# A scheduler's cost model with measured durations and a clock, and two wide f32 matmuls for 24 narrow ones, in a hybrid retention/SSD layer

### What is the reference?

```python
h = x * (1 + sc1) + sh1
q, k, v, g, z, xbc, dt_raw = jnp.split(h @ p['w_in'], IN_SPLITS, axis=-1)
o_ret = silu(g) * rms_norm(bidir_scan(q, k, v, v, lg_f, lg_b, ...))          # 4 heads
xs, bm, cm = split(silu(depthwise_conv(xbc)))
dt_f = softplus(dt_raw + dt_bias_fwd); la_f = dt_f * -exp(a_log_fwd)         # and backward
y = bidir_scan(cm, bm, xs * dt_f, xs * dt_b, la_f, la_b, ...) + d_skip * xs   # 8 heads
o_ssd = rms_norm(y * silu(z)) * ssd_norm_w
x = layer_norm(ALPHA * x + g1 * (concat([o_ret, o_ssd]) @ w_out))
h2 = x * (1 + sc2) + sh2
x = layer_norm(ALPHA * x + g2 * ((silu(h2 @ w_gate) * (h2 @ w_up)) @ w_down))
```

### What does the change do?

The scheduler's estimates are replaced. Durations have other constants, latency and occupancy are told apart, transfers depend on the length of their rows, and VectorE is slowed while GpSimd is busy. TensorE's clock is modelled: a matmul's time grows by its stream time when little streamed in the window before. A new rule picks a wide matmul before a narrow one when the recent stream is low. And the token sums go over all blocks in one matmul each.

```diff
     def op(self, eng, fn, reads, writes, cost, table=None, slow=False):
+        o.occ = {PE: cost, ACT: max(cost - 0.115, 0.09), DVE: max(cost - 0.088, 0.07), POOL: max(cost - 0.05, 0.05), SP: cost}[eng]
+        o.cost = cost + 0.165 if eng == PE else cost
...
     def dma(...):
-        o.cost = 2.5 + nbytes / 290e3
+        o.cost = 3.5 + dma_time(nbytes, rowb)
...
+def dma_time(nbytes, rowb):
+    return max(nbytes / rowb * (0.022 + rowb / 27100.0) / 15.5, nbytes / 340e3)
...
+    def full_clock(self, t):
+        w = int(t / CLKWIN + self.phase)
+        return self.stream.get(w - 1, 0.0) >= 0.33 * CLKWIN
...
+    def place(self, o):
...
+            if o.slow and self.pool_busy > st:
+                extra = 0.45 * o.cost
+            if e == PE:
+                if not self.full_clock(st):
+                    extra += o.stream
...
+    def run(self, key):
...
+            elif e == PE and a[0][2].stream < 0.03 and self.recent * math.exp(-(t - self.recent_t) / 2.0) < 0.6:
+                for ent in sorted(a)[:200]:
+                    if ent[2].stream > 0.05 and ent[0] < a[0][0] + 60.0:
+                        pick = ent
+                        break
...
     def mm(out, lhsT, rhs, start, stop):
-        c = max(0.027, 0.004 + n_ * 0.000414) * (4.0 if rhs.dtype == F32 else 1.0)
+        c = max(0.027, 0.004 + n_ * 0.000414) if rhs.dtype != F32 else max(0.27, 0.1 + n_ * 0.00167)
+        o.stream = n_ / 2400.0 * (2.0 if rhs.dtype == F32 else 1.0)
...
     def vcost(eng, out, ins):
-            return 0.07 + n_ * 0.00225
-        if n_ <= 16:
-            return 0.12
+            return 0.08 + n_ * 0.00222
...
+        if n_ <= 16:
+            return 0.2
...
-    for b in range(NTT):
-        mm(PS(7, 16, b * 16), utri_f[:], LA[:, b, :], True, True)
-        mm(PS(7, 16, 192 + b * 16), ones_f[:], LA[:, b, :], True, True)
+    LAf = LA.rearrange("p b d -> p (b d)")
+    mm(PS(7, 192), utri_f[:], LAf, True, True)
+    mm(PS(7, 192, 192), ones_f[:], LAf, True, True)
```

More of the change, by code:

```diff
@@ L34 @@
     __slots__ = ("idx", "eng", "fn", "is_dma", "dsem", "dval", "deps", "inc", "cval", "cost", "fin", "npend", "succ", "start",
-                 "aps", "table", "prio", "nbytes", "out")
+                 "aps", "table", "prio", "nbytes", "out", "occ", "slow", "rowb", "stream")
     def __init__(self, idx, eng, fn, is_dma):
@@ L41, in __init__ @@
         self.start, self.aps, self.table, self.prio, self.nbytes, self.out = 0.0, None, None, 0.0, 0, False
+        self.occ, self.slow, self.rowb, self.stream = 0.3, False, 4096, 0.0
 class Prog:
@@ L128, in _record, with op @@
         op.deps = sorted(deps, key=lambda o: o.idx)
-    def op(self, eng, fn, reads, writes, cost, table=None):
+    def op(self, eng, fn, reads, writes, cost, table=None, slow=False):
         o = Op(len(self.ops), eng, fn, False)
-        o.cost, o.table, o.prio = cost, table, self.prio
+        o.occ = {PE: cost, ACT: max(cost - 0.115, 0.09), DVE: max(cost - 0.088, 0.07), POOL: max(cost - 0.05, 0.05), SP: cost}[eng]
+        o.cost = cost + 0.165 if eng == PE else cost
+        o.table, o.prio, o.slow = table, self.prio, slow
         self.ops.append(o)
@@ L135, in op, with dma @@
         return o
-    def dma(self, eng, fn, semkey, reads, writes, nbytes, is_output=False, after=()):
+    def dma(self, eng, fn, semkey, reads, writes, nbytes, is_output=False, after=(), rowb=4096):
         o = Op(len(self.ops), eng, fn, True)
         o.nbytes, o.prio = nbytes, self.prio
-        o.cost = 2.5 + nbytes / 290e3
+        o.rowb = rowb
+        o.cost = 3.5 + dma_time(nbytes, rowb)
         ent = self.dma_sems.setdefault(semkey, [None, 0])
@@ L166, in schedule @@
                 d.succ.append(o)
[L168 to L175, removed]
         bl = [0.0] * len(ops)
         for o in reversed(ops):
-            m = 0.0
+            m = o.cost
             for s_ in o.succ:
-                v = bl[s_.idx] + lat(o, s_)
+                v = bl[s_.idx] + edge(o, s_)
@@ L182, in schedule @@
                 if v > m:
                     m = v
-            bl[o.idx] = o.cost + m
+            bl[o.idx] = m
         pr = [bl[o.idx] + o.prio for o in ops]
[L186 to L258, removed]
@@ L259, in schedule @@
-        self.est_total = max(o.fin for o in ops)
-        return order
+        return Sim(ops).run(lambda o: -pr[o.idx])
     def emit(self, stack):
@@ L265, in emit @@
         self.order = order
+        self.est_total = max(o.fin for o in self.ops)
         esem = {e: stack.enter_context(nc.semaphore("c_" + e)) for e in ENGS}
@@ L347, with edge @@
 TABWAIT = 6.0
+CLKWIN = 3.4133
+def dma_time(nbytes, rowb):
+    return max(nbytes / rowb * (0.022 + rowb / 27100.0) / 15.5, nbytes / 340e3)
+def edge(d, o):
+    if d.is_dma:
+        return d.cost
+    if d.eng == o.eng:
+        if o.eng == PE and not o.is_dma:
+            return d.occ
+        return d.cost if o.eng != PE else d.occ
+    if o.is_dma:
+        return d.cost + (0.6 if o.eng == POOL else 0.13)
+    if o.eng == PE:
+        return d.cost + 0.15
+    if o.eng == POOL:
+        return d.cost + (0.2 if d.eng == ACT else 0.14)
+    return d.cost + 0.1
@@ new lines, with __init__, note_stream, start_of @@
+class Sim:
+    def __init__(self, ops):
+        self.ops = ops
+        self.npend = [len(o.deps) for o in ops]
+        self.ready = [0.0] * len(ops)
+        self.t = {e: 0.0 for e in ENGS}
+        self.order = {e: [] for e in ENGS}
+        self.table = "S"
+        self.loads = 0
+        self.pipe = 0.0
+        self.queue = {POOL: 5.5, SP: 3.0}
+        self.pool_busy = 0.0
+        self.stream = {}
+        self.recent, self.recent_t = 1.0, 0.0
+        self.halves, self.phase = 0, 0.0
+    def full_clock(self, t):
+        w = int(t / CLKWIN + self.phase)
+        return self.stream.get(w - 1, 0.0) >= 0.33 * CLKWIN
+    def note_stream(self, o):
+        w = int(o.start / CLKWIN + self.phase)
+        self.stream[w] = self.stream.get(w, 0.0) + o.stream
+        self.recent *= math.exp(-(o.start - self.recent_t) / 2.0)
+        self.recent_t = o.start
+        self.recent += o.stream / 2.0
+    def start_of(self, o):
+        return max(self.t[o.eng], self.ready[o.idx])
+    def place(self, o):
+        e = o.eng
+        st = self.start_of(o)
+        if o.table is not None and o.table != self.table:
+            self.table = o.table
+            self.loads += 1
+            st += 1.3
+        o.start = st
+        if o.is_dma:
+            self.t[e] = st + (0.85 if e == POOL else 0.42)
+            s0 = max(st + (2.3 if e == POOL else 1.3), self.pipe, self.queue[e])
+            self.pipe = s0 + dma_time(o.nbytes, o.rowb)
+            self.queue[e] = self.pipe
+            o.fin = self.pipe + 1.3
+            done = o.fin
+        else:
+            extra = 0.0
+            if o.slow and self.pool_busy > st:
[3 more added lines that the diff above has]
+                    extra += o.stream
+                    self.halves += 1
+                self.note_stream(o)
+            self.t[e] = st + o.occ + extra
+            o.fin = st + o.cost + extra
+            done = None
+        if e == POOL and not o.is_dma:
+            self.pool_busy = o.fin
+        self.order[e].append(o)
+        out = []
+        for s_ in o.succ:
+            r = done if o.is_dma else o.fin - o.cost + edge(o, s_)
+            if r > self.ready[s_.idx]:
+                self.ready[s_.idx] = r
+            self.npend[s_.idx] -= 1
+            if self.npend[s_.idx] == 0:
+                out.append(s_)
+        return out
+    def run(self, key):
+        pend = {e: [] for e in ENGS}
+        avail = {e: [] for e in ENGS}
+        for o in self.ops:
+            if self.npend[o.idx] == 0:
+                heapq.heappush(pend[o.eng], (0.0, o.idx, o))
+        done, n = 0, len(self.ops)
+        while done < n:
+            best = None
+            for e in ENGS:
+                p, a = pend[e], avail[e]
+                while p and p[0][0] <= self.t[e]:
+                    rt, idx, o = heapq.heappop(p)
+                    heapq.heappush(a, (key(o), idx, o))
+                if a:
+                    t = self.t[e]
+                elif p:
+                    t = p[0][0]
+                else:
+                    continue
+                if best is None or t < best[0]:
+                    best = (t, e)
+            assert best is not None
+            t, e = best
+            p, a = pend[e], avail[e]
+            while p and p[0][0] <= t + 1e-9:
+                rt, idx, o = heapq.heappop(p)
+                heapq.heappush(a, (key(o), idx, o))
+            pick = None
+            if e == ACT and a[0][2].table not in (None, self.table):
+                for ent in sorted(a)[:40]:
+                    if ent[2].table in (None, self.table) and ent[0] < a[0][0] + TABWAIT:
+                        pick = ent
+                        break
+            if pick is not None:
+                a.remove(pick)
```

(76 more changed lines are left out.)

### What did one profiled run look like?

How to read it: one execution, slowest core, us unless ns; L and a number is a source line. 1 busy time by engine, 2 the same in 40 slices (tenths; PEclk the granted TensorE clock), 3 DMA queues, 4 the chain that set the end, 5 groups by cost and what they waited for, 6 DMA issues and landing times.

```text
span 757.0 us, 13080 instructions; the slowest of 8 cores (746.4 to 757.0 us)
## 1 busy us (share of the span) xinstructions
PE 698.6 (92%) x4406; PEld 366.2 (48%) x4406; DVE 364.4 (48%) x747; ACT 329.5 (44%) x626; POOL 258.2 (34%) x243
## 2 busy tenths in 40 slices
PE   0489999999999998997989999999999999999995
PEld 0346455655565553555554544444444444444442
DVE  1337216344689989477676312122112210078766
ACT  1238449668787365968586311111111110032211
POOL 4011230076465868857949930100000000000000
PEclk9899899899999999997989999999999999999999
DMA  7999931229474094993004981784443330222121
GB/s 157 141 252 139 176 65 23 35 52 129 73 103 67 1 162 122 253 188 115 1 29 50 159 126 21 94 110 56 55 57 56 50 53 10 53 115 112 56 83 57
DMA packets 62321, 69.21 MB, mean 91 GB/s; under 512 B 6160, under 2 KB 51888, under 8 KB 62256
## 3 DMA queue, kind: packets, MB, share of 16 engines
q0 software_dynamic: 46752, 38.36, 37.3%
q1 hardware_dynamic: 15504, 30.01, 12.3%
HBM read 98.32 MB, written 8.40 MB: 141 GB/s over the span
## 4 chain that ended last, share of the span: by engine, by line
PE 84%; DMA 6%; issue 4%; DVE 2%; ACT 2%; POOL 1%; DVEq 0%; ACTq 0%; SPq 0%; POOLq 0%
PE psum L440 82%; DMA arena<-w_in 4%; PE psum L507 3%; ACT arena L454 2%; DMA arena<-x 1%; POOL arena L474 1%; DVE arena L474 1%; DVE arena L481 1%; DVE arena L486 1%; POOL arena L501 0%; DVE arena L491 0%; DVE psum L474 0%; DVEq L329 0%; ACTq L329 0%; ACT L454 0%
## 5 line engine op out<-in xcount | busy, mean ns | idle before, releaser
L440 PE MATMUL psum<-arena 128*128 128x512 bf16 (+7 forms) x4200 | 671.1, 318 | 42.0 <-DMA arena<-w_ada 22.8
L440 PEld LDWEIGHTS psum<-arena 128*128 128x128 bf16 (+2 forms) x4200 | 339.5, 100 | 366.9 <-issue 69.9
L454 ACT ACTIVATE arena<-psum 128x512 bf16<-128x512 f32 (+2 forms) x228 | 128.6, 588 | 238.0 <-PE psum L440 226.8
L474 POOL TENSOR_TENSOR arena<-arena 128x512 bf16<-128x512 bf16 (+3 forms) x154 | 199.3, 1317 | 91.4 <-ACT arena L454 38.6
L454 ACT ACTIVATE arena<-arena 128x512 bf16<-128x512 f32 (+7 forms) x256 | 133.6, 545 | 138.5 <-DVE arena L486 68.6
L474 DVE TENSOR_TENSOR arena<-arena,psum 128x512 bf16<-128x512 bf16 (+3 forms) x115 | 83.8, 737 | 221.5 <-PE psum L440 200.9
L474 DVE TENSOR_TENSOR arena<-psum,arena 128x512 f32<-128x512 f32 (+3 forms) x116 | 71.9, 632 | 35.2 <-PE psum L440 30.7
L454 ACT ACT_TABLE_LOAD x34 | 43.6, 1283 | 26.1 <-PE psum L440 16.8
L474 DVE TENSOR_TENSOR psum<-psum,arena 128x512 f32<-128x512 f32 x56 | 37.3, 693 | 27.6 <-PE psum L440 21.7
L454 ACT ACTIVATE arena<-psum,arena 128x512 bf16<-128x512 f32 (+1 forms) x48 | 33.4, 707 | 21.3 <-PE psum L440 18.0
L507 PE MATMUL psum<-arena 128*128 128x128 f32 (+2 forms) x206 | 35.0, 313 | 7.4 <-ACT arena L454 2.9
(11 more groups left out here) (19 smaller groups left out, 67.2 us busy)
## 6 DMA issues: line engine op xcount, KB each, us to landing
arena<-w_ada POOLq DMA_DIRECT2D x12, 1024.0 KB, 19.1
arena<-x SPq DMA_DIRECT2D x6, 1024.0 KB, 14.6
arena<-w_in POOLq DMA_DIRECT2D x6, 1024.0 KB, 14.3
arena<-x SPq DMA_DIRECT2D x12, 512.0 KB, 7.7
arena<-w_gate POOLq DMA_DIRECT2D x11, 512.0 KB, 7.0
arena<-w_up POOLq DMA_DIRECT2D x11, 512.0 KB, 8.9
y<-arena SPq DMA_DIRECT2D x11, 512.0 KB, 2.6
arena<-w_down POOLq DMA_DIRECT2D x5, 1024.0 KB, 9.2
```

The costliest lines, as they stand in the source:

```text
L440: return P.op(PE, lambda e: e.matmul(out, lhsT=lhsT, rhs=rhs, start=start, stop=stop), [lhsT, rhs], [out], c)
L454: return P.op(ACT, lambda e: e.activation(out=out, in_=in_, func=func, **kw), [in_] + [v_ for v_ in (bias, scale) if isap(v_)], [out] + ([ ...
L474: return P.op(veng(eng), lambda e: e.tensor_tensor(out=out, in0=in0, in1=in1, op=op), [in0, in1], [out], vcost(eng, out, [in0, in1]))
```

### How fast was the old version?

| | before |
|---|---|
| time, median of 3 | 756.59 us |
| profiled execution: time / span of the slowest core | 758.07 / 757.0 us |
| spans of the 8 cores | 746.4 to 757.0 us |
| busy PE / DVE / ACT / POOL | 698.6 / 364.4 / 329.5 / 258.2 us |
| mean granted TensorE clock, slowest core / all | 0.968 / 0.968 to 0.982 |
| chain that ended last | PE 84%, DMA 6%, issue 4%, DVE 2%, ACT 2% |

### What happened to the run time?

Run time went up by 0.84%.

The changed kernel takes 764.21 us (median of 10) against 758.34 us for the kernel before (10 runs beside it). The ratio is 1.0084, 95% interval 1.0071 to 1.0097: 0.8% slower, clear of noise though less than 2%, where 740.7 us was forecast. A few executions on both sides were disturbed by a lower clock of a whole die (up to 846.9 us); the ratio leaves them out. The kernel before took 758.3 us beside the changed kernel and 756.4 to 756.9 us beside the experiments, so a difference in us between the changed kernel and an experiment is uncertain by about 2 us; where it matters the ratios are given too.

What follows compares the result with a forecast made beforehand. TensorE was taken to bound the kernel, busy 698.6 of 757.0 us. 756.6 - 8.6 (token sums) - 5.3 (scans' idle time) - 2 (clock) = 740.7 us, 80% range 724 to 757 us.

Steps and rivals of the forecast that it cites:

- Start-up should not move, the waits are for transfers of fixed priority.: Start of the kernel: waits of 22.8 and 5.1 us for w_ada and w_in stay, as their transfers keep fixed priorities.
- The token sums leave an engine that has other work waiting, 8.6 us.: Decay-table sums on TensorE: 9.54 us of 16-column f32 matmuls become two of 192 columns, about 0.9 us; gain 8.6 us.
- Half of the idle time in the serial stretches comes back, 5.3 us, and 2 us of clock.: Scans' serial stretches: of 10.7 us TensorE idle time, 5.3 us return through reordering, plus about 2 us of lost clock.
- The way to slower that was named: Eight forward retention steps: wide matmuls ahead of narrow ones delay each about 1.7 us, 14 us in all; kernel about 771 us.

### Why was the prediction wrong?

**Main cause: the new order of work, which costs 16 to 17 us, 6 to 8 of them in start-up.** The two wide sums gave 9.1 us under the old order (747.3 us against 756.4, ratio 0.9878); with the new order they took 764.2 us (1.0084). In start-up the new model takes two transfers of w_ada, the weights of the modulation's shift, for landed too early, by 6 to 7 us on core 2, and places their narrow 2-column matmuls ahead of most of the transposes of the third 512-token chunk and of its projection. TensorE's instruction stream has that order, so it waits for the weights (1.9 and 3.1 us on that core), its granted clock falls (0.66 between 60 and 80 us on that core, 1.00 in the kernel before), and it starts the projection at 72 us instead of 58 (over eight cores 69.3 to 72.9 instead of 58.3 to 63.1). With only the modelled landing of these two transfers put 8 us later, the changed kernel took 756.3 us (1.0007) instead of 764.2. With the same two landings made early in the kernel before, that took 759.7 us against 756.4. What costs the rest, some 10 us behind start-up, is not shown.

In the prediction's own terms, three steps failed by about as much each. Between points of equal work (the same count of streamed matmul columns), as the median of six cores, the changed kernel lost 8.6 us up to 80 us, where nothing was forecast; lost 1.9 us from 80 to 180 us, where the token sums should have given 8.6; and lost 1.9 us from 180 to 420 us, where idle time and clock should have given 7.3. The kernel's time rose by less than their sum, since it is that of the slowest core.

**"Start-up should not move, the waits are for transfers of fixed priority."** This step failed. The transfers moved little: GpSimd issued the first of the two w_ada slots at 39.5 to 44.1 us on the eight cores before and at 40.0 to 43.9 us after (medians 42.1 and 43.2). What stands behind the wait on TensorE changed: the wait was put in front of work that could have run. The work that the kernel before had done by 76.0 us (median of six cores) took until 84.6 us.

**"The token sums leave an engine that has other work waiting, 8.6 us."** Right in size under the old order, in part by luck: the two wide matmuls alone in the kernel before gave 9.1 us. The row of 9.54 us that the term came from was misread. It holds 39 of the 48 records of the narrow matmuls and the eight 512-column matmuls behind them; the narrow ones take 6.9 us from start to next start, the wide ones that replace them 0.65 us, so 6.3 us go, and the eight 512-column matmuls ran at the lower clock, which accounts for an estimated 1.5 us more (up to 0.43 us each instead of 0.22). Under the new order the step was wrong: with the 24 narrow matmuls put back, the changed kernel took 760.5 us, against 764.2 with the wide ones. There the narrow ones stood among 512-column ones at full clock and took 4.2 us from start to next start, so 3.5 us at most were to be won. And the time they left was not filled: between 140 and 180 us TensorE of the changed kernel is idle for 4.0 us and at the lower clock for 6.8, with the narrow ones put back 1.0 and 0. I added a gain read from one order to a forecast for another.

Which wait swallows it is not settled. VectorE's casts of the decay tables took 1.2 instead of 0.35 us while GpSimd worked; with the two kept apart by a dependency the casts were fast and the time did not fall (757.0 against 756.3 us with start-up put right, 763.1 to 765.7 against 764.2 without), but GpSimd's work then began later. By stretches, with wide sums and the old order up to a point, the kernel took 747.3 us (old order throughout), 753.4 (up to 180 us) and 757.1 (up to 80 us). So the new order also costs about 10 us behind start-up, spread over the tables and scans, and the parts do not add: with the new order, its start-up put right, up to 180 us and the old behind, 756.7, and with that new order throughout 756.3. No run takes the wide-before-narrow rule, the modelled clock or the new durations alone, so which of them sorts these stages worse is open.

**"Half of the idle time in the serial stretches comes back, 5.3 us, and 2 us of clock."** This step failed too. On the slowest core of each profile the idle time in the three windows of the scans that it was read from (285 to 300, 340 to 350, 380 to 390 us) fell from 10.7 to 8.4 us, and at equal work the stretch from 260 to 320 us gained 2.7 us (59.3 to 56.6). But those before and behind it lost 2.2 (80.0 to 82.2, from 180 to 260 us) and 2.4 (99.8 to 102.2, from 320 to 420 us). The clock gained in the windows was lost elsewhere: from 260 to 320 us the time at the lower level fell from 3.4 to 0 us, but from 320 to 420 us it rose from 10.2 to 13.7, and up to 80 us from 8.5 to 13.7.

**The way to slower that was named**, wide matmuls put before the retention's narrow ones for 14 us, did not show at that size: the retention's stretch, 320 to 420 us, lost 2.4 us.

### What carries over to other kernels?

Under a static order, a landing modelled too early is dear, since the first narrow consumer of the transfer holds up everything behind it, while 8 us more in the model cost nothing here (74.6 us to the mark at 80 us, 76.0 in the kernel before). Look in the trace at what stands right behind each wait for a transfer, and leave a margin in the model there. A gain read from one order of work holds for that order; change the order and the local repair in two runs, since here the wide sums alone were worth 9.1 us and the pair cost 6. And before a row of a merged timeline becomes a price, count its records by form: here eight of 47 were other matmuls.

### What did the runs show of the hardware?

A VectorE cast of 384 columns took 0.35 us alone and 1.21 us between GpSimd products of about 1.04 us each, a 128x128 scaling 0.28 and 1.06; the model slows only VectorE operations with two inputs from SBUF, and by 45%. The Trainium skill, page "SBUF — State Buffer", section "Who interferes with whom", says that casts and `tensor_scalar` in their two-port modes share a port pair with GpSimd, and that the second to come waits for the whole instruction. The trace agrees: the slow ones are longer by 0.8 to 0.9 us, somewhat under one GpSimd product.

The 24 narrow f32 matmuls leave 48 records. In one block they were busy for 7.1 us and took 6.9 us from start to next start: 0.112 us a record at full clock and, once the granted clock had fallen amid them, 0.213 us. Spread among 512-column matmuls, at a granted clock of 1.00, they were busy for 6.5 us and took 4.2 us from start to next start. The two of 192 columns took 0.65 us.
